# Values as the stationary operand in the probabilities-values product, with the gate transposed

**Profile.** One profiled execution on the slowest core, in us unless ns is written; L12 is line 12 of the kernel. 1 busy time (PEld: TensorE's weight loads), 2 busy tenths in 40 slices (PEclk: granted clock), 3 DMA queues, 4 the chain that ended last, 5 costly groups with the idle time before them and its releaser, 6 DMA issues.

```text
span 595.8 us, 7802 instructions; the slowest of 8 cores (543.1 to 595.8 us)
## 1 busy us (share of the span) xinstructions
PE 527.0 (88%) x2932; PEld 435.6 (73%) x2932; DVE 332.5 (56%) x529; ACT 236.8 (40%) x470; POOL 29.1 (5%) x68
## 2 busy tenths in 40 slices
PE   1464499999999999998999999999999998999792
PEld 0013378887888878886898888988888877788681
DVE  0024635346676767666255568585568436777712
ACT  1018633336233465641262533437044445354201
POOL 1000000000000101020000000020010000000101
PEclk9999889999999999999999999999999999899987
DMA  7996478942222246343344303023552671525101
GB/s 242 317 333 225 159 207 266 326 179 64 86 72 72 72 148 228 126 156 116 132 142 142 108 34 133 11 89 130 177 177 74 217 255 32 195 76 177 36 1 76
DMA packets 20014, 86.49 MB, mean 145 GB/s; under 512 B 2168, under 2 KB 7168, under 8 KB 12800
## 3 DMA queue, kind: packets, MB, share of 16 engines
q1 hardware_dynamic: 19968, 85.90, 43.1%
HBM read 81.69 MB, written 4.20 MB: 144 GB/s over the span
## 4 chain that ended last, share of the span: by engine, by line
PE 73%; DVE 9%; ACT 6%; DMA 5%; issue 4%; POOL 1%; SPq 1%; DVEq 0%; ACTq 0%; POOLq 0%
PE bank L1129 27%; PE bank L1132 26%; PE bank L1081 5%; PE bank L1249 5%; PE bank L1232 5%; DMA p_t<-in_w_ada 5%; DVE wl L893 2%; ACT p_sb L801 2%; ACT x_t L745 2%; PE bank L1180 1%; PE bank L1167 1%; PE bank L1191 1%; PE bank L1192 1%; DVE p_sb L1013 1%; ACT wh L757 1%
## 5 line engine op out<-in xcount | busy, mean ns | idle before, releaser
L893 DVE TENSOR_TENSOR wl<-stage,wh 128x1024 fp32r<-128x1024 f32 (+1 forms) x104 | 117.8, 1158 | 59.2 <-ACT wh L757 58.8
L1129 PE MATMUL bank<-wh,hh 128*128 128x512 f32 (+1 forms) x448 | 112.4, 395 | 19.3 <-DVE hl L890 10.0
L757 ACT ACTIVATE wh<-stage 128x1024 fp32r<-128x1024 f32 (+1 forms) x104 | 100.1, 1003 | 55.5 <-PE bank L1132 26.0
L1129 PEld LDWEIGHTS bank<-wh,hh 128*128 128x128 f32 x448 | 80.5, 195 | 36.9 <-issue 11.9
L1132 PE MATMUL bank<-wh,hl 128*128 128x512 f32 (+1 forms) x448 | 104.3, 375 | 0.0
L1132 PEld LDWEIGHTS bank<-wh,hl 128*128 128x128 f32 x448 | 80.3, 188 | 15.8
L1132 PE MATMUL bank<-wl,hh 128*128 128x512 f32 (+1 forms) x224 | 60.4, 391 | 0.0
L1129 PE MATMUL bank<-wl,hh 128*128 128x512 f32 (+1 forms) x224 | 57.1, 377 | 0.0
L801 ACT ACTIVATE p_sb<-p_sb,small 128x256 f32<-128x256 f32 x64 | 31.6, 496 | 55.3 <-DVE small L1025 55.3
L1129 PEld LDWEIGHTS bank<-wl,hh 128*128 128x128 f32 x224 | 41.0, 191 | 8.1
L1132 PEld LDWEIGHTS bank<-wl,hh 128*128 128x128 f32 x224 | 38.0, 189 | 5.8
(11 more groups left out here) (117 smaller groups left out, 580.8 us busy)
## 6 DMA issues: line engine op xcount, KB each, us to landing
stage<-in_w_blocks SPq DMA_DIRECT2D x46, 1024.0 KB, 5.2
x_row<-in_x_rows SPq DMA_DIRECT2D x8, 512.0 KB, 4.4
x_t<-in_x_cols SPq DMA_DIRECT2D x8, 512.0 KB, 5.1
rx<-in_x_rows SPq DMA_DIRECT2D x8, 512.0 KB, 3.8
out_y_own<-rx SPq DMA_DIRECT2D x8, 512.0 KB, 3.2
ret<-in_w_ada SPq DMA_DIRECT2D x3, 1024.0 KB, 10.1
rx<-in_w_ada SPq DMA_DIRECT2D x3, 1024.0 KB, 11.6
stage<-in_w_kv SPq DMA_DIRECT2D x6, 512.0 KB, 5.2
```

What stands on the lines that cost most here:

```text
L757: A(weight_quarter(wh, q), raw_quarter(q), ACT.Copy).then_inc(w_hi, 1)
L893: V.tensor_tensor(weight_quarter(wl, key), raw_quarter(key), weight_quarter(wh, key).bitcast(F32), ALU.subtract).then_inc(w_lo, 1)
L1129: mm(z_bank[d % 2][:, 0:n], a, b, start=i == 0, stop=False)
```

**Timings so far.**

- device time, median of 3 runs: 598.61 us (595.82 to 599.61)
- profiled execution: its own time: 597.7 us
- profiled execution: span of the slowest core (core 0): 595.8 us
- PE busy on core 0: 527.0 us (88%)
- weight loads busy (PEld): 435.6 us (73%)
- DVE busy: 332.5 us (56%)
- ACT busy: 236.8 us (40%)
- chain that ended last: PE 73%, DVE 9%, ACT 6%, DMA 5%

**Task.**

```python
def _sink_attend(q, k, v, sink, mask):
    s = jnp.einsum('...qhgd,...khd->...hgqk', q, k).astype(jnp.float32) * (ATT_HEAD_DIM ** -0.5)
    if mask is not None:
        s = jnp.where(mask, s, -jnp.inf)
    sk = sink.astype(jnp.float32).reshape(ATT_KV_HEADS, ATT_GROUP)[:, :, None, None]
    m = jnp.maximum(jnp.max(s, axis=-1, keepdims=True), sk)
    p = jnp.exp(s - m)
    denom = jnp.sum(p, axis=-1, keepdims=True) + jnp.exp(sk - m)
    return jnp.einsum('...hgqk,...khd->...qhgd', (p / denom).astype(v.dtype), v)
...
    a_out = a_out * jax.nn.silu(ag)
    y = jnp.concatenate([r_out, a_out], axis=-1) @ w_out
    x = x + gate * y
```

**Change tried.** The product pv now holds the 64 value columns of one key/value head as the stationary operand and streams the probabilities of its four heads (512 columns); the two key/value heads take the two halves of the array's columns. Its result is already transposed (features by rows), and ScalarE copies it to rx. The gate row is multiplied by 0.5 and by the reciprocal of the denominators before it is transposed (aG); after the transposition (aT) VectorE multiplies it with the copied product, ScalarE takes the high part, and a new step aL subtracts for the low part. The output products and the residual load wait for aL.

```diff
@@ -71,7 +71,7 @@
 
     SCORE_USERS = ("upd", "sc", "out")
 
-    ORDER = ("U", "R0", "VD", "aT", "rT", "kT", "qT", "akT", "aqT", "pT", "pv", "upd", "out", "sc", "as", "Y", "fin", "W", "rG", "aG", "X")
+    ORDER = ("U", "R0", "VD", "aL", "aT", "rT", "kT", "qT", "akT", "aqT", "pT", "pv", "upd", "out", "sc", "as", "Y", "fin", "W", "rG", "aG", "X")
 
     def __init__(self, core):
         self.core = core
@@ -153,8 +153,11 @@
             elif kind == "pv" and ("E", ("ag", ("own", key))) in self.nth:
                 after(0, "aG", key)
             elif kind == "aG":
+                after(2, "aT", key)
+            elif kind == "aT":
+                after(1, "aL", key)
+            elif kind == "aL":
                 after(0, "X", key)
-                after(2, "aT", key)
             elif kind == "fin":
                 after(2, "Y", key)
 
@@ -207,7 +210,7 @@
         def dense(block, key, weight, ends_block=False, ends_h=False):
             need(*(("W", 4 * weight + q) for q in range(4)))
             if block in ("o0", "o1"):
-                need(("rT", key[1]), ("aT", key[1]))
+                need(("rT", key[1]), ("aL", key[1]))
             else:
                 while block == "aq" and gate:
                     put(*(late or gate).pop(0))
@@ -352,7 +355,7 @@
         av_row = sb("av_row", [P, KV_RING, P])
         old_kt = sb("old_kt", [P, P])
         old_v = sb("old_v", [P, P])
-        small = sb("small", [P, 240])
+        small = sb("small", [P, 256])
         at = [0]
 
         def piece(n):
@@ -375,7 +378,8 @@
         h_scale = piece(2 * KC).rearrange("p (k c) -> p k c", c=2)
         gn_var, gn_rstd = piece(RH), piece(RH)
         f_ssq, f_mean, f_rstd = piece(2), piece(1), piece(1)
-        neg_sink, s_max, s_bias, s_arg, p_sum, p_sink, rden = (piece(QH) for _ in range(7))
+        neg_sink, s_max, s_bias, s_arg, p_sum, p_sink = (piece(QH) for _ in range(6))
+        rden = piece(GROUP * QH).rearrange("p (s h) -> p s h", s=GROUP)
         gn_stats = sb("gn_stats", [P, RH, 6])
         gn_mv = sb("gn_mv", [P, RH, 2])
 
@@ -428,7 +432,7 @@
             "ak_turned", "akt_done", "kv_out", "aq_turned", "aqt_done", "as_ready", "as_masked", "mask_loaded"))
         max_done, bias_done, arg_done, exp_done, sink_done, p_turned, pv_ready, den_done, rden_done = (sem(n) for n in (
             "max_done", "bias_done", "arg_done", "exp_done", "sink_done", "p_turned", "pv_ready", "den_done", "rden_done"))
-        a_gated, a_turned, a_hi = sem("a_gated"), sem("a_turned"), sem("a_hi")
+        a_gated, a_turned, a_hi, a_lo = sem("a_gated"), sem("a_turned"), sem("a_hi"), sem("a_lo")
 
         res_loaded = [sem(f"res{i}_loaded") for i in range(GROUP)]
         x_added, f_sq, f_sum, f_mean_done, f_rstd_done, fin_done, y_stored = (sem(n) for n in (
@@ -648,7 +652,7 @@
                         sp.dma_start(mask[:, :], mask_tab[0]).then_inc(mask_loaded, 16)
                     elif kind == "X":
                         sp.wait_ge(r_gated, plan.through("rG", key))
-                        sp.wait_ge(a_gated, plan.through("aG", key))
+                        sp.wait_ge(a_lo, plan.through("aL", key))
                         sp.dma_start(rx[:, plan.slot[key]].rearrange("p a n -> p (a n)"), x_rows[plan.tiles[key]]
                                      ).then_inc(res_loaded[plan.slot[key]], 16)
                         if plan.is_sample(key):
@@ -812,8 +816,12 @@
                         act.wait_ge(r_turned, plan.through(kind, key))
                         A(y_half(plan, key, 0, 0), tr_of(plan, kind, key)[:, :], ACT.Copy).then_inc(r_hi, 1)
                     elif kind == "aT":
-                        act.wait_ge(a_turned, plan.through(kind, key))
-                        A(y_half(plan, key, 0, 1), tr_of(plan, kind, key)[:, :], ACT.Copy).then_inc(a_hi, 1)
+                        act.wait_ge(*tr_used(plan, kind, key))
+                        A(y_half(plan, key, 0, 1), rx[:, plan.slot[key], A_O], ACT.Copy).then_inc(a_hi, 1)
+                    elif kind == "pv":
+                        act.wait_ge(pv_ready, plan.through(kind, key))
+                        rows_stored(act, plan, key)
+                        A(rx[:, plan.slot[key], A_O], tr_of(plan, kind, key)[:, :], ACT.Copy).then_inc(tr_emptied[plan.turn[kind, key] % 2], 1)
                     elif kind == "fin":
 
                         wait(act, q_turned, seen["qT"])
@@ -989,15 +997,25 @@
                         dve.wait_ge(*z_used(plan, "rg", ("own", key)))
                         V.scalar_tensor_tensor(gate, gate, 0.5, rx[:, plan.slot[key], R_N], ALU.mult, ALU.mult).then_inc(r_gated, 1)
                     elif kind == "aG":
-                        gate = gate_row(plan, "ag", key)
+                        gate = heads(gate_row(plan, "ag", key), QH)
+                        dve.wait_ge(*z_used(plan, "ag", ("own", key)))
+                        dve.wait_ge(rden_done, plan.through("pv", key))
+                        r = rden[:, plan.slot[key]].unsqueeze(2).to_broadcast([P, QH, HD])
+                        V.scalar_tensor_tensor(gate, gate, 0.5, r, ALU.mult, ALU.mult).then_inc(a_gated, 1)
+                    elif kind == "rT":
+                        dve.wait_ge(r_hi, plan.through(kind, key))
+                        V.tensor_tensor(y_half(plan, key, 1, 0), tr_of(plan, kind, key)[:, :],
+                                        y_half(plan, key, 0, 0).bitcast(F32), ALU.subtract).then_inc(tr_emptied[plan.turn[kind, key] % 2], 1)
+                    elif kind == "aT":
+
+                        dve.wait_ge(a_turned, plan.through(kind, key))
                         dve.wait_ge(*tr_used(plan, "pv", key))
-                        dve.wait_ge(*z_used(plan, "ag", ("own", key)))
-                        V.scalar_tensor_tensor(gate, gate, 0.5, rx[:, plan.slot[key], A_O], ALU.mult, ALU.mult).then_inc(a_gated, 1)
-                    elif kind in ("rT", "aT"):
-                        half, hi_done = (0, r_hi) if kind == "rT" else (1, a_hi)
-                        dve.wait_ge(hi_done, plan.through(kind, key))
-                        V.tensor_tensor(y_half(plan, key, 1, half), tr_of(plan, kind, key)[:, :],
-                                        y_half(plan, key, 0, half).bitcast(F32), ALU.subtract).then_inc(tr_emptied[plan.turn[kind, key] % 2], 1)
+                        V.tensor_tensor(rx[:, plan.slot[key], A_O], tr_of(plan, kind, key)[:, :], rx[:, plan.slot[key], A_O],
+                                        ALU.mult).then_inc(tr_emptied[plan.turn[kind, key] % 2], 1)
+                    elif kind == "aL":
+                        dve.wait_ge(a_hi, plan.through("aT", key))
+                        V.tensor_tensor(y_half(plan, key, 1, 1), rx[:, plan.slot[key], A_O],
+                                        y_half(plan, key, 0, 1).bitcast(F32), ALU.subtract).then_inc(a_lo, 1)
                     elif kind == "as":
                         n = plan.through(kind, key)
                         if key == 0:
@@ -1035,21 +1053,14 @@
                         if r == P_ROUNDS - 1:
                             dve.wait_ge(sink_done, n)
                             dve.wait_ge(exp_done, 2 * n)
-                            V.tensor_tensor(rden, p_sum, p_sink, ALU.add).then_inc(den_done, 1)
+                            by_group = rden[:, plan.slot[j]].rearrange("p (j g) -> p g j", g=2)
+                            V.tensor_tensor(by_group, *(x.rearrange("p (g j) -> p g j", g=2) for x in (p_sum, p_sink)), ALU.add
+                                            ).then_inc(den_done, 1)
                             dve.wait_ge(den_done, n)
-                            V.reciprocal(rden, rden).then_inc(rden_done, 1)
+                            V.reciprocal(rden[:, plan.slot[j]], rden[:, plan.slot[j]]).then_inc(rden_done, 1)
                         if r % 2:
                             dve.wait_ge(p_turned, plan.through(kind, key))
                             V.tensor_copy(p_round(r), tr_of(plan, kind, key)[:, :]).then_inc(tr_emptied[plan.turn[kind, key] % 2], 1)
-                    elif kind == "pv":
-                        n = plan.through(kind, key)
-                        dve.wait_ge(pv_ready, n)
-                        dve.wait_ge(rden_done, n)
-                        rows_stored(dve, plan, key)
-                        r = rden.rearrange("p (g j) -> p j g", g=2).unsqueeze(3).to_broadcast([P, 4, 2, HD])
-                        V.tensor_tensor(rx[:, plan.slot[key], A_O].rearrange("p (j g d) -> p j g d", j=4, g=2),
-                                        tr_of(plan, kind, key)[:, :].rearrange("p (j g d) -> p j g d", j=4, g=2), r,
-                                        ALU.mult).then_inc(tr_emptied[plan.turn[kind, key] % 2], 1)
                     elif kind == "fin":
                         rows = rx[:, plan.slot[key]].rearrange("p a n -> p (a n)")
                         dve.wait_ge(f_rstd_done, plan.through(kind, key))
@@ -1114,7 +1125,7 @@
```

(15 more changed lines are left out.)

**Outcome.** The kernel now needs 1.3% more time.

The changed kernel takes 606.75 us (median of 4 runs, 606.05 to 607.48) against 598.19 us before: a ratio of 1.0128, with an interval of 1.0083 to 1.0174. The predicted 590.5 us (586 to 596) missed on the wrong side.

What follows compares the result with a forecast made beforehand. TensorE was taken to bound the stages, with core 7 ending last: 590.7 - 3.2 + 1.0 = 588.5 us, plus 1.9 us between span and device time, 590.4 us; predicted 590.5 us, range 586 to 596 us.

Steps and rivals of the forecast that it cites:

- The product costs 2.1 us per tile instead of 3.68 us.: Product of probabilities and values: four products of 512 columns replace sixteen of 64, two side by side, saving 1.6 us per tile.
- This time is on the path of every core, 12.8 us on core 0 and 3.2 us on core 7, and core 7 then sets the end.: TensorE runs the product without a gap after a dense one; core 7, with two tiles, becomes slowest and cuts off the gain.
- Three steps after the transposition instead of two cost an estimated 1.5 us, less 0.48 us that the gate no longer waits, at the last tile's output product.: Core 7's last output product, which waited 2.98 us for copy and subtraction: a longer tail, entered in the sum as +1.0 us.
- The stretch at half clock stays as it is.: Behind the 2.98 us gap ahead of core 7's last output product: 3.75 us for eight products, unchanged.
- If the half-width products do not overlap, 618 us.: Strongest way to the slow side: eight records of about 770 ns, 6.2 us per tile, core 0 ending at about 618 us.

**Why the prediction was wrong.**

The forecast was 590.5 us; measured were 606.75 us. **The main cause is the place of the new last subtraction in VectorE's queue.** The change makes the chain behind the gate's transposition longer: a multiplication on VectorE, a copy on ScalarE and a subtraction on VectorE, where there were a copy and a subtraction. The schedule puts the subtraction (the step aL, for the low part of the gated rows) one slot behind the transposition. At the first output product of a group of two tiles it then stands behind the next tile's statistics, a weight split and a head norm that waits for GpSimd: ready at 554.94 us, started at 561.76 us, with TensorE idle for 6.28 us where it was idle for 0.88 us before. On core 0, which ends last, it also stands behind the residual addition of another tile in each of the two groups of three, and TensorE waits 4.73 and 2.22 us where it did not wait before. Moving the step to right behind the transposition, and nothing else, took the kernel from 606.75 to 597.02 us; with the old product and a chain of the same length, the same move took it from 611.91 to 601.52 us.

Step by step:

- *The product costs 2.1 us per tile instead of 3.68 us.* Right: 1.94 us, 15.5 us for eight tiles instead of 29.4 us. The Trainium skill ("TensorEngine Tiling (Array Packing)", section "Theoretical Speedup") gives up to 2x for a stationary operand of at most 64 columns; the trace agrees that two run together, with eight records of 592 ns inside 1.94 us, their starts in pairs (554.81 and 554.82 us). That the old cost lay in the number of weight loads was not tested by itself.
- *This time is on the path of every core, 12.8 us on core 0 and 3.2 us on core 7, and core 7 then sets the end.* Partly right. With the product changed and the longer chain left out (no multiplication of gate and product), the kernel took 590.94 us and core 7 ended last. But core 0 gained 8 us. From the start of the output product that the new product divides to that product's last eight records, core 0 took 7.36 us before and 5.87 us after, so about 1.5 us per tile come through, 12 us in all. Of these, two waits that the long product had covered took back 2.3 us: one for a weight split grew from 0.20 to 1.71 us and one for the gate from 0.48 to 1.31 us. Another 1.7 us went at the start of the second group, where behind a wait of unchanged length TensorE's records took half-clock times. The two waits are in core 7 as well (1.71 and 1.34 us with the subtraction at once), so the forecast gave it too much too. That a product follows another without a gap, as the forecast argued, says that an engine was busy, not that the others were ready for it to be sooner.
- *Three steps after the transposition instead of two cost an estimated 1.5 us, less 0.48 us that the gate no longer waits, at the last tile's output product.* This is the step that failed. It took the third step to run as soon as its input was there, and it looked at the end of the kernel alone. That last gap went from 2.98 to 3.16 us. The loss came earlier: at the first output product of each group of two, 0.88 to 6.28 us, and on core 0 in both groups of three, from nothing to 4.73 and 2.22 us. The 0.48 us came back only because the new gap let the gate get ahead: with the subtraction at once, or without the longer chain, the wait for the gate was 1.35 and 1.31 us.
- *The stretch at half clock stays as it is.* Wrong: there was a second one in each group of two, at a granted clock of 0.50 behind the new gap, and on core 0 one behind each new gap in the groups of three (eight records in 3.65 and 3.28 us instead of 2.1). On core 0 TensorE's busy time apart from the product rose by some 10 us (from 527.0 - 29.4 = 497.6 to 522.8 - 15.5 = 507.3 us; rough, as neighbouring records overlap), 4.3 us of it in one group of 128 output records.
- *If the half-width products do not overlap, 618 us.* It did not happen; the time ended on the slow side in another way.

The sum by runs: 597.5 us before; the product without the longer chain, -6.6 us; the multiplication, copy and subtraction in a row, +6.1 us; the last of them one slot late, +9.7 us; together 606.7 us. These are differences of whole kernel times, and the core that ends last changes on the way: core 7, then core 3 or 7, then core 0. By core, the late slot is worth about 12 us on core 0 and about 1 us on core 7. So even with the step in its place the change brought nothing (597.02 against 597.78 us): in groups of two, and cores 3 and 7 have no others, the longer chain holds up the same two output products by 1.4 us each, the two uncovered waits stay, and the half clock takes its share. That share was not measured by itself.

**What to carry to other kernels.**

A step split off a dependent chain has to be placed in the queue of the engine that runs it: look at what that engine does between the moment the input is ready and the next slot, above all whether something there waits for a third engine or for a load. When a product is made shorter, ask which waits of other engines it covered. A small gap ahead of TensorE is to be priced with the stretch at lower clock that may follow it.

**What the hardware showed beyond expectation.**

The clock fell after gaps that look short beside the work around them, and the length of the gap alone did not decide it. On core 0, behind a gap of 0.88 us before the change, the granted clock of the next 5 us was 1.00; behind 2.27 us, in the changed kernel with the subtraction at once, it was 0.66:

```profile
548.00:553.00 5.00, 4.75 (x14) 0.66 0.32 108
```

and behind 2.99 us (before) and 6.28 us (changed) 0.50. In the chain of the changed kernel the twelve records of the half product behind the 6.28 us gap took 5.38 us, where 2.72 us is usual. But a gap of one length went both ways. Behind the wait of 2.44 us at the start of core 0's second group, the next eight records before and after the change were:

```profile
272.15 2.09 PE L1129 MATMUL bank<-wh,hh 128*128 128x512 f32 x8
...
274.14 3.67 PE L1140 MATMUL bank<-wh,hh 128*128 128x512 f32 x8
```

In the changed kernel a gap of 1.71 us left the next eight records at 2.09 us on core 0 and was followed by eight of 3.62 us on core 3. Wherever an output product stood behind a gap of 4.37 us or more, its first eight records took 3.61 to 3.75 us. What besides the gap decides it, no run here shows.
